# First mixer: the triangular inverse as 64-wide diagonal blocks of both chunks, its plain form by block transposes on VectorE

### What does this kernel compute?

```python
def rwkv7_time_mix(r, k, v, w_down, a_down, g_down, ...):
    ...
    def step(state, inp):
        r_t, w_t, k_t, v_t, kk_t, b_t = inp
        sa = jnp.einsum('bhvk,bhk->bhv', state, -kk_t)
        state = (state * w_t[:, :, None, :] + sa[..., None] * b_t[:, :, None, :]
                 + v_t[..., None] * k_t[:, :, None, :])
        return state, jnp.einsum('bhvk,bhk->bhv', state, r_t)
    ...
    _, y = lax.scan(step, state0, xs)
    ...
    y = ((y - mu) * lax.rsqrt(var + RW_GN_EPS)).reshape(b, s, c) * lnx_g + lnx_b
    bonus = jnp.sum(r_h * k_h * r_k, axis=-1, keepdims=True) * v_h
    y = (y + bonus.reshape(b, s, c)) * g
    return y.astype(out_dtype)

def even_layer(...):
    ...
    y_a = rwkv7_time_mix(...)
    y_b = mla_attention(...)
    h = h + jnp.concatenate([y_a, y_b], axis=-1) @ w_out
    return h + swiglu(rmsnorm(h, norm_ffn), ffn_wg, ffn_wu, ffn_wd)
```

### What does the change do?

Only the two 64-wide diagonal blocks of each 128-wide matrix are inverted, for both chunks in alternating rounds of five levels (2 to 32). The blocks of token half 0 lie on partitions 0 to 63, those of half 1 on 64 to 127, so that a product is 64 by 64 and the halves use different rows and columns of TensorE. Only the transposed form is updated by a product (`joined`), which VectorE writes into place by a copy predicated on the level's mask; the plain form is made from it by VectorE's transpose of 32 by 32 blocks. The off-diagonal 64-wide block is not inverted: each solve is done in halves (`solved`), the second half's right side getting the product of the off-diagonal block and the first half's solution. The other products with the keys are copied from PSUM by ScalarE, without their mask, and masked in place by GpSimd. Products that accumulate from several sources start in a bank cleared by a bf16 product with zeros. Pieces of the out projection are put between the steps of the second solve, and one weight of the ring is loaded earlier. The diff without the lists of semaphores and some addresses; of the code that goes, which is shown above, only single lines stand here:

```diff
@@ -51,7 +53,7 @@
-LEVELS = (2, 4, 8, 16, 32, 64)
+LEVELS = (2, 4, 8, 16, 32)
...
     strict, incl = (i < j), (i <= j)
-    c["mask4"] = np.concatenate([strict, incl, strict, incl], 1)
-    c["level1"] = (i == j + 1) & (i % 2 == 1)
+    c["mask3"] = np.concatenate([strict, incl, incl], 1)
+    d = np.arange(HD)[None, :]
+    c["diagonal"] = np.concatenate([-1.0 * (i % HD < d), (i < HD) * np.ones((P, HD))], 1)
+    c["eye"] = (i % HD == d)
     for m in (1,) + LEVELS:
-        c[f"levelT{m}"] = (i // (2 * m) == j // (2 * m)) & (i // m < j // m)
+        c[f"level{m}"] = (i % HD // (2 * m) == d // (2 * m)) & (i % HD // m < d // m)
...
+        AT0, AT1 = arena[:, DECAYS:DECAYS + NH * 384], arena[:, 0:NH * 384]
+        AT = [x.rearrange("p (h q s) -> p h q s", h=NH, q=3) for x in (AT0, AT1)]
+        BLOCK0, BLOCK1 = DECAYS + NH * 384, NH * 384
+        ATb = [chunks(arena[:, x:x + NH * P], NH) for x in (BLOCK0, BLOCK1)]
+        assert BLOCK0 + NH * P <= LEVEL
+        flat_D, flat_DT, flat_G = [[arena[:, LEVEL + (2 * k + a) * NH * HD:LEVEL + (2 * k + a + 1) * NH * HD] for a in range(TT)]
+                                   for k in range(3)]
+        Dm, DmT, Gm = [[chunks(x, NH) for x in k] for k in (flat_D, flat_DT, flat_G)]
...
+            def diagonal(a):
+                lo = a * P
+                two = [V.claim(pe), V.claim(pe, 1)]
+                last = [None, None]
+                for h in range(NH):
+                    c, b, k = h // 2, HD * (h % 2), h % 2
+                    o = two[k][:, c * P:(c + 1) * P]
+                    mm(o[0:HD], Bs[b:b + HD, c, lo:lo + HD], KR[b:b + HD, c, a, 0, :])
+                    last[k] = mm(o[HD:P, 0:HD], Bs[b:b + HD, c, lo + HD:lo + P], KR[b:b + HD, c, a, 0, HD:P])
+                for k in range(2):
+                    V.fill(last[k])
             def decayed(a, h):
                 lo, hi = a * P, (a + 1) * P
                 c, b = h // 2, HD * (h % 2)
...
+                bank = A.claim(pe)
+                mm(bank[:, 0:T], Ks[b:b + HD, c, lo:hi], KR[b:b + HD, c, a].rearrange("p k t -> p (k t)"))
+                A.fill(mm(bank[:, T:T + P], Bs[b:b + HD, c, lo:hi], KR[b:b + HD, c, a, 1, :]))
+            def by_blocks(ch, left, right):
+                two = [ch.claim(pe), ch.claim(pe, 1)]
+                last = [None, None]
+                for turn in range(2):
+                    for i in range(4):
+                        for k in range(2):
+                            h, b = 4 * k + i, HD * ((turn + k) % 2)
+                            last[k] = mm(two[k][b:b + HD, i * HD:(i + 1) * HD], left[b:b + HD, h, 0:HD], right[b:b + HD, h, :])
+                ch.fill(last[0])
+                return ch.fill(last[1])
+            carried_at = [0, 0]
+            def carried(a, n):
+                pe.wait_ge(S[f"inverse{a}"], n + 1)
+                carried_at[a] = by_blocks(A, ATb[a], Dm[a])
+            def joined(a):
+                pe.wait_ge(A.freed, carried_at[a])
+                by_blocks(V, Gm[a], DmT[a])
+            def cleared(bank):
+                mm(bank[:, :], zero16[:, :], zero16[:, 0:1].broadcast_to([P, 512]), stop=False)
+                return bank
+            def heads(h):
+                return slice(h * HD, (h + 1) * HD)
+            def right_side(a):
+                pe.wait_ge(S["masked"], NH * (a + 1))
+                bank = cleared(A.claim(pe))
+                for h in range(NH):
+                    last = mm(bank[:, heads(h)], AT[a][:, h, 0, :], vtok[:, a, heads(h)], start=False, stop=False)
+                if a:
+                    pe.wait_ge(S["state_ready"], 1)
+                    for c in range(GC):
+                        last = mm(bank[:, c * P:(c + 1) * P], KR[:, c, a, 0, :], Sbd[:, c, :], start=False, stop=False)
+                last.then_inc(S["solve_x"], 1)
+                return bank
+            def solved(a, x, between):
+                u = A.claim(pe, 1)
+                pe.wait_ge(S[f"inverse{a}"], len(LEVELS) + 1)
+                pe.wait_ge(S["solve_x_taken"], a + 1)
+                for h in range(NH):
+                    last = mm(u[0:HD, heads(h)], DmT[a][0:HD, h, :], Xn[0:HD, heads(h)])
+                last.then_inc(S["solve_u"], 1)
+                between[0]()
+                pe.wait_ge(S["solve_u_taken"], a + 1)
+                for h in range(NH):
+                    last = mm(x[HD:P, heads(h)], ATb[a][0:HD, h, HD:P], Ut[0:HD, heads(h)], start=False)
+                nx = A.fill(last)
+                between[1]()
+                pe.wait_ge(A.freed, nx)
+                for h in range(NH):
+                    last = mm(u[HD:P, heads(h)], DmT[a][HD:P, h, :], Xn[HD:P, heads(h)])
+                return A.fill(last)
+            def rows_out(bank, h):
+                return bank[HD * (h % 2):HD * (h % 2) + HD, (h // 2) * P:(h // 2 + 1) * P]
+            def outputs_begun(a):
+                bank = cleared(A.claim(pe))
+                for c in range(GC):
+                    if a:
+                        mm(bank[:, c * P:(c + 1) * P], Sbd[:, c, :], KR[:, c, a, 1, :], start=False, stop=False)
+                for h in range(NH):
+                    mm(rows_out(bank, h), vtok[:, a, heads(h)], AT[a][:, h, 1, :], start=False, stop=False)
+                return bank
+            def outputs_ended(a, bank):
+                for h in range(NH):
...
+            for n in range(len(LEVELS)):
+                carried(0, n)
+                decayed(*next(pairs))
+                if n:
+                    joined(1)
+                joined(0)
+                carried(1, n)
+                for _ in range(2):
+                    if n < len(LEVELS) - 1 or _ == 0:
+                        decayed(*next(pairs))
+            x0 = right_side(0)
+            joined(1)
+            def state_begun():
+                bank = cleared(V.claim(pe))
+                for c in range(GC):
+                    mm(bank[:, c * P:(c + 1) * P], Ktok[:, c * P:(c + 1) * P], vtok[:, 0, c * P:(c + 1) * P], start=False, stop=False)
+                state.append(bank)
+            state = []
+            u0 = solved(0, x0, (state_begun, lambda: None))
+            y0 = outputs_begun(0)
+            pe.wait_ge(A.freed, u0)
+            for c in range(GC):
+                last = mm(state[0][:, c * P:(c + 1) * P], Btok[:, c * P:(c + 1) * P], Ut[:, c * P:(c + 1) * P], start=False)
+            V.fill(last)
+            y_filled = outputs_ended(0, y0)
+            centred(0, y_filled)
+            x1 = right_side(1)
             pe.wait_ge(S["act_lo"], attended)
-            out_part(0, 0, (4, 5), 1)
+            u1 = solved(1, x1, (lambda: out_part(0, 0, (4, 5), 2), lambda: out_part(0, 0, (6, 7))))
+            group_sums(0)
+            y1 = outputs_begun(1)
+            pe.wait_ge(A.freed, u1)
+            y_filled = outputs_ended(1, y1)
+            out_part(0, 1, (4, 5))
+            spread(0)
             centred(1, y_filled)
-            out_part(0, 0, (6, 7))
+            out_part(0, 1, (6, 7))
+            out_part(1, 0, (4, 5), 2)
             group_sums(1)
-            out_part(0, 1, (4, 5, 6, 7))
+            out_part(1, 0, (6, 7))
+            out_part(1, 1, (4, 5, 6, 7))
             spread(1)
-            out_part(1, 0, (4, 5, 6, 7), 1)
-            out_part(1, 1, (4, 5, 6, 7))
...
+            def from_decayed(a, h):
                 bank = A.take(act)
...
+                A.free(a_(AT[a][:, h].rearrange("p q s -> p (q s)"), bank[:, 0:384], ACT.Copy))
+                done["decayed", a, h] = A.nc
+            def carried(a):
+                for k in range(2):
+                    evac(Gm[a][:, 4 * k:4 * k + 4, :], 256)
+            def solve_in(a):
+                act.wait_ge(S["solve_x"], a + 1)
+                x, u = [banks[A.which[(A.nc + i) % 4]] for i in range(2)]
+                st.say(a_(Xn[0:HD], x[0:HD, :], ACT.Copy, scale=-1.0), "solve_x_taken")
+                act.wait_ge(S["solve_u"], a + 1)
+                st.say(a_(Ut[0:HD], u[0:HD, :], ACT.Copy), "solve_u_taken")
+                x = A.take(act)
+                A.free(a_(Xn[HD:P], x[HD:P, :], ACT.Copy, scale=-1.0))
+                u = A.take(act)
+                A.free(a_(Ut[HD:P], u[HD:P, :], ACT.Copy))
+            def outputs(a):
                 bank = A.take(act)
                 A.free(a_(yT[:, :, a * P:(a + 1) * P], bank[:, :].rearrange("p (c t) -> p c t", c=GC), ACT.Copy))
                 done["y", a] = A.nc
+            pairs = iter(itertools.product(range(TT), range(NH)))
+            for _ in range(2):
+                from_decayed(*next(pairs))
+            for k in range(len(LEVELS)):
+                carried(0)
+                from_decayed(*next(pairs))
+                carried(1)
+                for _ in range(2):
+                    if k < len(LEVELS) - 1 or _ == 0:
+                        from_decayed(*next(pairs))
+                if k in (1, 2):
+                    hi(n + k - 1)
+                if k == 3:
```

(196 more changed lines are left out.)

4 lines of the change are left out of this document (removed).

### Where does the old version spend its time?

The page is one execution under the profiler, slowest core; times in us unless marked ns, Lnnn a source line. Parts: engine busy times, 40 slices in busy tenths (PEclk is TensorE's granted clock), DMA queues, the critical chain, the costliest instruction groups (busy, mean ns, idle before and its releaser), DMA issues.

```text
span 1919.2 us, 28133 instructions
## 1 busy us (share of the span) xinstructions
PE 1856.4 (97%) x11154; PEld 1614.1 (84%) x11154; DVE 1455.5 (76%) x1628; ACT 1137.3 (59%) x1237; POOL 78.2 (4%) x101
## 2 busy tenths in 40 slices
PE   8889999999999899999999999999999999899997
PEld 7768889998889788888888888888888887889997
DVE  5687666556363788988889889888898887786685
ACT  6441243334443767767677677676676766665753
POOL 0020000001030000000000000000000000201010
PEclk9999999999898899999999999999999999999999
DMA  8200045454331798989889898898888988533431
GB/s 337 81 1 1 1 170 181 177 192 159 110 111 45 292 372 344 353 340 368 355 346 360 332 373 356 340 367 355 345 352 340 373 349 329 217 132 135 173 132 45
DMA packets 64209, 467.45 MB, mean 244 GB/s; under 512 B 7248, under 2 KB 7376, under 8 KB 7888
## 3 DMA queue, kind: packets, MB, share of 16 engines
q1 hardware_dynamic: 64080, 465.66, 62.4%
HBM read 464.58 MB, written 1.05 MB: 243 GB/s over the span
## 4 chain that ended last, share of the span: by engine, by line
PE 85%; DVE 8%; ACT 2%; issue 2%; DMA 1%; POOL 0%; ACTq 0%; DVEq 0%; SPq 0%; POOLq 0%
PE bank L565 83%; PE bank L575 2%; DVE split_ring L2117 2%; ACT arena L1538 1%; DMA weight_ring<-w_dram 1%; ACT split_ring L1538 0%; DVE operand_low L2163 0%; DVE arena L2153 0%; DVE arena L2909 0%; ACT late_high L1538 0%; DMA hT<-x_dram 0%; DVE arena L2154 0%; DVE arena L2122 0%; ACT operand_high L1538 0%; ACT L1538 0%
## 5 line engine op out<-in xcount | busy, mean ns | idle before, releaser
L2755 DVE TENSOR_TENSOR moe_pair_low<-weight_ring,moe_pair_high 128x2048 fp32r<-128x2048 f32 x225 | 506.8, 2286 | 13.1 <-ACT moe_pair_high L1538 12.9
L1538 ACT ACTIVATE moe_pair_high<-weight_ring 128x2048 fp32r<-128x2048 f32 x225 | 426.4, 1917 | 32.9 <-DMA weight_ring<-w_dram 31.3
L565 PE MATMUL bank<-moe_pair_high,operand_high 128*128 128x512 f32 x896 | 354.6, 396 | 2.4 <-DVE operand_low L2762 2.4
L565 PE MATMUL bank<-moe_pair_high,operand_low 128*128 128x512 f32 x896 | 352.1, 393 | 0.0
L565 PE MATMUL bank<-operand_high,split_ring 128*128 128x256 f32 x1536 | 293.5, 286 | 4.9 <-ACT split_ring L1538 3.2
L1538 ACT ACTIVATE arena<-bank 128x256 f32<-128x256 f32 (+4 forms) x209 | 89.3, 439 | 349.6 <-PE bank L565 325.9
L565 PEld LDWEIGHTS bank<-operand_high,split_ring 128*128 128x128 f32 x1536 | 241.3, 192 | 10.6 <-issue 4.7
L565 PE MATMUL bank<-moe_pair_low,operand_high 128*128 128x512 f32 x896 | 223.4, 391 | 0.0
L565 PEld LDWEIGHTS bank<-moe_pair_high,operand_high 128*128 128x128 f32 x896 | 169.0, 189 | 39.6 <-issue 2.6
L565 PEld LDWEIGHTS bank<-moe_pair_high,operand_low 128*128 128x128 f32 x896 | 169.0, 189 | 36.4
L565 PEld LDWEIGHTS bank<-moe_pair_low,operand_high 128*128 128x128 f32 x896 | 168.2, 188 | 37.3
(11 more groups left out here) (316 smaller groups left out, 3141.3 us busy)
## 6 DMA issues: line engine op xcount, KB each, us to landing
weight_ring<-w_dram SPq DMA_DIRECT2D x381, 1024.0 KB, 6.9
arena<-w_dram SPq DMA_DIRECT2D x55, 1024.0 KB, 4.8
constants<-const_dram SPq DMA_DIRECT2D x1, 3124.0 KB, 17.7
parameters<-param_dram SPq DMA_DIRECT2D x1, 2896.5 KB, 25.5
hT<-x_dram SPq DMA_DIRECT2D x1, 1024.0 KB, 4.9
out_dram<-squares SPq DMA_DIRECT2D x4, 256.0 KB, 2.0
constants<-const_dram SPq DMA_DIRECT2D x1, 128.0 KB, 4.7
parameters<-param_dram SPq DMA_DIRECT2D x1, 54.5 KB, 4.5
```

The costliest lines, as they stand in the source:

```text
L565: return pe.matmul(out, lhsT, rhs, start=start, stop=stop, skip_group_check=True)
L1538: return act.activation(out, in_, f, **kw)
L2755: tt(low_, raw_, high_.bitcast(F32), ALU.subtract).then_inc(moe_split, 1)
```

### What were the times without the change?

| of the profiled execution | value |
|---|---|
| time of three executions, median | 1921.1 us |
| span of the profiled execution | 1919.2 us |
| TensorE busy (matmuls) | 1856.4 us (97%), 11154 matmuls |
| VectorE busy | 1455.5 us (76%) |
| ScalarE busy | 1137.3 us (59%) |
| GpSimd busy | 78.2 us (4%) |
| chain that ended last | TensorE 85%, VectorE 8%, ScalarE 2%, issue 2%, DMA 1% |
| HBM | 467 MB moved, 244 GB/s over the span |

### What did the forecast say?

TensorE was taken to bound the 124.0 us stretch before layer one's output; five rounds of 46 us plus 5 start, 13 and 16 solves, 12 tail and 4 waits make 96, 28 us less: 1893 us, range 1879 to 1910.

### Faster or slower?

Faster: a run takes 2.4% less time than it did.

The kernel takes 1877.27 us after the change (median of 4 executions, 1874.75 to 1879.25) for 1922.12 us before: a ratio of 0.9763, with a 95% interval of 0.9743 to 0.9782. The span of the profiled execution fell from 1919.2 to 1875.1 us. So the change is faster, as forecast, but by 45 us and not by 28.

The account below looks back on a forecast made before the run.

Parts of the forecast that it names:

- That TensorE sets the stretch and a saving there reaches the end: Stretch until the inverse is done: TensorE busy 115.5 of 124.0 us, so every microsecond saved there should reach the end.
- The price of a small product: Level products: with both sides halved, a 64x64 matmul record should cost about 0.055 us, estimated from 0.109 for half a weight.
- The waits between rounds: Between the five rounds: 4 us, since copies, predicated copies and block transposes now stand between matmuls.
- That masks off VectorE bring nothing by themselves: In the stretch: VectorE hides behind TensorE, so only fewer or cheaper matmuls save time; masks go to ScalarE and GpSimd.
- Start and solves: Around the rounds: 5 us to start, 13 and 16 us for the two solves, now with four hand-offs each.
- The tail: End of the stretch, after the solves: 12 us, against 10.7 before.
- The strongest counter-case: Rounds: small matmuls cost no less than 0.109 us, or short gaps halve the clock; a round 16 us, time about 1928.

### Why the forecast had the direction right and the size too small

**The main cause.** The inverse bounds this stretch by TensorE, and the change made the same inverse cheap for TensorE: 272 products of 128x128 became 320 of 64x64, each two records, and a record went from 0.118 us (32 in 3.77 us on the timeline before) to 0.035. In sum, 544 x 0.118 = 64 us became 640 x 0.035 = 22 us. That is 42 of the 46.9 us by which TensorE's busy time in the stretch fell (115.54 to 68.68); its idle time rose by 3.1 us. Two things do it, and an experiment parts them. With neighbouring products kept in one quarter of TensorE (64 of its rows and 64 of its columns) a record cost 0.056 us, so 640 would take 36 us: 28 us come from fewer rows and columns. Alternating the quarters brings it to 0.035 and gives the other 13 us; with that alternation alone taken out, the five rounds were 10.4 us longer and the kernel 8.5 us slower. What the change does outside the rounds was not tried by itself; solves and tail together became 8.7 us longer.

**That TensorE sets the stretch and a saving there reaches the end: right.** The stretch lost 43.8 us (124.04 to 80.24), the span 44.1.

**The price of a small product: the step that failed.** The forecast halved the price that it read for a half weight, 0.109 us a record, to 0.055, made a round of 7.0 us of level products and 2.1 us of products with the keys from it, five rounds 46 us, and added 4 us of waits. It left out that the diff changes quarters from one product to the next, and that such neighbours overlap. 0.055 is what products one after another in the same quarter cost (0.056 measured): with the order of the products changed so, the kernel took 1887.62 us (1885 by its ratio to the kernel before), inside the range of 1879 to 1910. With the alternation the rounds took 31.5 us for the 50 forecast, and the time, 1877.27 us, fell 1.7 us below the range. Of these 18.5 us, 13.8 are level products (21.2 us for 5 x 7.0; one call of 1.1 us lies behind the rounds), 2.5 are products with the keys, which overlap in pairs too (8.0 us for 10.5), 1.7 are waits, and 0.5 is rounding. Against them stand 4.4 us more in the tail and 1.7 us less in the start and the solves.

That the forecast's price met the one in the same quarter is luck, since the 0.109 was misread. It is the busy time of a group of 128 records (64 weight columns, 128 moving columns) divided by their count; but records of other groups run among them, and the busy time of each group covers the others'. On TensorE's timeline of the kernel before (start, length, what) such products, of heads that alternate between the halves of TensorE's columns, and below them products with 8 weight columns, all in the same columns:

```profile
189.72 0.44 PE L565 MATMUL bank<-arena 128*64 128x128 f32 x4
189.94 0.44 PE L565 MATMUL bank<-arena,rwkv_scratch 128*64 128x128 f32 x4
190.16 0.44 PE L565 MATMUL bank<-arena 128*64 128x128 f32 x4
...
202.76 1.04 PE L565 MATMUL bank<-arena,constants 128*8 128x128 f32 x8
```

Four records begin every 0.22 us, so one costs 0.055, half of the 0.118 of a full weight. It is not the narrow weight that does it: with 8 weight columns in one place a record costs 1.04 / 8 = 0.13 us.

The profile before showed the overlap for rows as well, and the forecast did not read it. On the same timeline, products over 64 rows, with heads alternating between the halves of the rows, then two of them alone, then a run in which neighbours share a half:

```profile
129.28 6.06 PE L565 MATMUL bank<-rwkv_scratch 64*128 64x256 f32 x48
...
149.12 1.13 PE L565 MATMUL bank<-rwkv_scratch 64*128 64x256 f32 x4
...
184.16 1.71 PE L565 MATMUL bank<-rwkv_scratch 64*128 64x128 f32 x16
```

The first line holds 32 records of 256 columns and 16 like those of the third line; without these 1.71 us a record costs (6.06 - 1.71) / 32 = 0.136 us, where the four alone, all of one half, cost 1.13 / 4 = 0.28. The kernel after shows it again: a pair of products with the keys in different halves of the rows takes as long as one.

```profile
136.31 0.93 PE L573 MATMUL bank<-rwkv_scratch 64*128 64x256 f32 x8
...
138.30 0.92 PE L573 MATMUL bank<-rwkv_scratch 64*128 64x256 f32 x4
```

The Trainium skill, in "TensorEngine Tiling (Array Packing)", section "Key Properties", says that tiles (parts of TensorE) work independently and can load weights and multiply in parallel; the table in its section "Theoretical Speedup" gives up to twice the speed for a dimension of at most 64. The trace agrees in kind: 2 times for the pair with different rows, 1.6 times (0.056 to 0.035) for the inverse's products. With 128 moving columns or more, different rows alone and different columns alone each about halved the price; which of them the 1.6 needs was not tried.

**The waits between rounds: 4 us forecast, 2.3 us of TensorE's rounds measured, and their cause named only by half.** Copies and transposes do stand between the products of one chunk, but the other chunk's products run meanwhile. With the chunks one after the other the kernel was 17.5 us slower, ten levels taking 49.6 us for 31.5, with 8.4 us more of idle time on TensorE and some 4.8 us lost to a lower clock: so the alternation of the chunks is what lets the cheap products count.

**The block transposes in place of products: 5 us in the rounds, none shown in the time.** With the plain form made by products again the rounds were 5.0 us longer, the solves behind them 1.75 us shorter at a higher granted clock (1.00 for 0.94), and the time (ratio 0.9769 for 0.9763) showed no difference, though its interval leaves room for some 4 us. The clock need not come from the added products: with VectorE doing the masks and no product added the solves ran at 1.00 as well. Against that run the stretch with the products is 4.3 us longer (83.3 us for 79.0). Why some 2.5 us of it are gone by the end stays open.

**That masks off VectorE bring nothing by themselves: right.** With the masks done by VectorE again the ratio was 0.9764; VectorE, which waits up to 3.75 us in each round of the kernel after, took them in without making the rounds longer (31.55 us for 31.50).

**Start and solves: right** (4.2 us for 5 forecast; 28.1 for 29).

**The tail: 16.5 us for 12 forecast.** ScalarE had the deviation for the second chunk's norm ready at 198.1 us, but VectorE was in 22 small operations for the last layers' decay, 4.4 us, and took its reciprocal only at 201.6. With these moved ahead of the first chunk's norm the tail took 13.3 us. Before the change they lay ahead of the second chunk's last update (226.7 to 231.1 us), while TensorE still had the right side of the solve to do.

**The strongest counter-case**, small products no cheaper than 0.109 us or half the clock in the rounds, did not come: the granted clock of the rounds is 1.00. It fell behind them, to 0.94 in the solves, 0.84 in the tail and 0.54 in the first 5.6 us behind the tail, where TensorE had waited 4.14 us for the norm. There a record of 256 columns takes 0.213 us for 0.117, some 2.3 us for the 24 records concerned.

### What carries over to other kernels?

Price a small product by its place as well as by its size: look in the profile for rows whose neighbours lie in different halves of TensorE's rows or columns, and divide their time on the timeline by the count, before scaling the price of large products. The busy time of a group divided by its count is no price where records of other groups run among its own. When a chain is made cheap for the engine that bounds it, interleave two independent chains, or the hand-offs take the gain back. Work parked on another engine behind the old bottleneck must be looked at again: once the bottleneck shrinks, it may stand in front of the end.

### What did the runs show of the hardware that was not expected?

An fp32 product with 64 rows, 64 weight columns and 64 moving columns cost 0.112 us among neighbours of the same quarter and 0.070 us among neighbours that alternate (two records each). With 128 rows, 64 weight columns and 128 moving columns, and neighbours in different halves of the columns, a record cost 0.055 us before the change, and with 128 weight columns 0.118.

The granted clock of the solves behind the rounds was 0.94 in the kernel after, and also with neighbours in one quarter, where TensorE idled for 0.01 us in the rounds; it was 1.00 with 8 calls of 16 products more, and also with the masks on VectorE, where TensorE idled for 2.3 us as in the kernel after. So how busy TensorE is in the rounds does not decide it by itself, and these runs do not show what does. With chunk after chunk, short rows of products with gaps of 0.75 and 1.61 us between them ran at a granted clock of 0.58.
